# Hybrid decoder step: VectorE's weight splits ahead of the unit waits in expert turns

## The edit

In the gate and up part of a turn, VectorE's split for unit 2f + 2 moves ahead of its wait for the gate unit of f, and the split for unit 2f + 3 moves from behind the product to ahead of the wait for the up unit of f. The waits, the operations and the order on the other engines are the same; the down part keeps its order.

```diff
@@ -2370,15 +2370,15 @@
                 e1 = it + 1 if isinstance(it, int) else (it + 1) % EXPERTS
                 for f in range(GF):
                     af, sg = AFG[:, f % 2, :], SGG[:, f % 2, :]
+                    split_turn(it, 2 * f)
                     dve.wait_ge(sem["unit_done"], it * EU + (base + 2 * f + 1))
                     both(sg, f % 2, "sums_v")
-                    split_turn(it, 2 * f)
+                    split_turn(it, 2 * f + 1)
                     dve.wait_ge(sem["unit_done"], it * EU + (base + 2 * f + 2))
                     both(af, 2 + f % 2, "sums_v")
                     dve.wait_ge(sem["sums_v"], it * (2 * GF) + (2 * f + 2))
                     dve.wait_ge(sem["ssilu_a"], it * GF + (f + 1))
                     tt(af, af, sg, ALU.mult, "saf_v")
-                    split_turn(it, 2 * f + 1)
                     dve.wait_ge(sem["sahi_a"], it * GF + (f + 1))
                     tt(AG[:, f, 1, :], af, AG[:, f, 0, :].bitcast(F32), ALU.subtract, "sglu_v")
                     if f == 3:
```

## What the kernel has to compute

```python
def _swiglu(h, wg, wu, wd):
    return (jax.nn.silu(h @ wg) * (h @ wu)) @ wd

def _moe(h, w_router, b_router, w_g, w_u, w_d):
    logits = (h @ w_router).astype(jnp.float32) + b_router.astype(jnp.float32)
    probs = jax.nn.softmax(logits, axis=-1)
    topv, topi = lax.top_k(probs, TOP_K)
    topv = topv / jnp.sum(topv, axis=-1, keepdims=True)
    gates = jnp.sum(jax.nn.one_hot(topi, N_EXPERTS, dtype=jnp.float32) * topv[..., None], axis=-2)
    y = jnp.zeros(h.shape, jnp.float32)
    for e in range(N_EXPERTS):
        y = y + gates[..., e:e + 1] * _swiglu(h, w_g[e], w_u[e], w_d[e]).astype(jnp.float32)
    return y.astype(h.dtype)
...
    x = x + _moe(h, moe_w_router[j], moe_b_router[j], moe_w_gate[j], moe_w_up[j], moe_w_down[j])
```

## The kernel as it stood

| what | value |
|---|---|
| time, median of 3 runs | 2034.6 us (2034.34 to 2034.68) |
| profiled execution, its own time | 2035.46 us |
| its span in the trace | 2033.7 us |
| TensorE (PE) busy | 1857.6 us, 91% |
| VectorE (DVE) busy | 1181.6 us, 58% |
| ScalarE (ACT) busy | 835.3 us, 41% |
| from one turn's first up sum to the next one's (1520.85 to 1596.66) | 75.8 us |
| ScalarE's copy of the product in a turn (1597.64) | 0.34 us |
| granted TensorE clock, 1350 to 1430 us / 1430 to 1910 us | 0.87 / 1.00 of full speed |

### One profiled run, no edit

The page is one execution under the profiler, slowest core; times in us unless marked ns, Lnnn a source line. Parts: engine busy times, 40 slices in busy tenths (PEclk is TensorE's granted clock), DMA queues, the critical chain, the costliest instruction groups (busy, mean ns, idle before and its releaser), DMA issues.

```text
span 2033.7 us, 35347 instructions
## 1 busy us (share of the span) xinstructions
PE 1857.6 (91%) x14277; PEld 1772.5 (87%) x14277; DVE 1181.6 (58%) x1755; ACT 835.3 (41%) x1276; POOL 186.5 (9%) x226
## 2 busy tenths in 40 slices
PE   5999989897999999989999988969999999999983
PEld 5988887797999999979988878959999999999973
DVE  4765444565333233366744347558788788888773
ACT  5532233434221223246222235235556556556552
POOL 2022200100100000010321001000000000000021
PEclk9999998898999999989999989979999999999995
DMA  5311021122952233222111211238778678778673
GB/s 159 89 42 43 22 75 57 37 66 64 412 200 92 84 91 105 84 66 78 43 32 36 70 57 46 68 117 255 224 248 276 215 247 273 216 247 272 217 220 88
DMA packets 74993, 271.20 MB, mean 133 GB/s; under 512 B 13728, under 2 KB 16176, under 8 KB 72832
## 3 DMA queue, kind: packets, MB, share of 16 engines
q1 hardware_dynamic: 63328, 219.77, 34.1%
q0 software_dynamic: 11552, 49.81, 7.4%
HBM read 234.22 MB, written 35.32 MB: 133 GB/s over the span
## 4 chain that ended last, share of the span: by engine, by line
PE 77%; DVE 11%; ACT 4%; issue 3%; DMA 2%; POOL 1%; DVEq 0%; POOLq 0%; SPq 0%; ACTq 0%
PE ps L647 76%; DVE sb_w_lo L2330 4%; DVE sb_s L1686 2%; DVE sb_afg L2366 1%; ACT sb_s L1205 1%; ACT sb_w_hi L1196 1%; DMA sb_w_raw<-in_wd 1%; DVE sb_s L1694 1%; PE ps L1135 1%; DVE sb_w_lo L1683 1%; POOL sb_y L505 1%; DVE sb_h_lo L1686 0%; ACT sb_ga L1205 0%; DVE sb_gb L1686 0%; PE ps L1125 0%
## 5 line engine op out<-in xcount | busy, mean ns | idle before, releaser
L647 PE MATMUL ps<-sb_h_hi,sb_w_hi 128*128 128x260 f32 x1904 | 557.6, 293 | 25.8 <-DVE sb_h_lo L1686 17.4
L647 PE MATMUL ps<-sb_h_hi,sb_w_lo 128*128 128x260 f32 x1904 | 547.8, 288 | 0.0
L647 PE MATMUL ps<-sb_h_lo,sb_w_hi 128*128 128x260 f32 x1904 | 547.2, 287 | 0.0
L647 PEld LDWEIGHTS ps<-sb_h_hi,sb_w_hi 128*128 128x128 f32 x1904 | 369.6, 194 | 36.9 <-issue 20.8
L647 PE MATMUL ps<-sb_hg,sb_w_hi 128*128 128x320 f32 x1408 | 379.0, 353 | 15.1 <-DVE sb_w_lo L2330 8.3
L1196 ACT ACTIVATE sb_w_hi<-sb_w_raw 128x1024 fp32r<-128x1024 f32 (+2 forms) x141 | 150.6, 1070 | 558.7 <-PE ps L647 558.4
L1619 ACT ACTIVATE sb_w_hi<-sb_w_raw 128x1024 fp32r<-128x1024 f32 (+1 forms) x241 | 276.1, 1146 | 251.7 <-PE ps L647 236.3
L647 PEld LDWEIGHTS ps<-sb_h_lo,sb_w_hi 128*128 128x128 f32 x1904 | 369.4, 194 | 1.2 <-issue 1.0
L647 PEld LDWEIGHTS ps<-sb_h_hi,sb_w_lo 128*128 128x128 f32 x1904 | 369.0, 194 | 0.0
L1683 DVE TENSOR_TENSOR sb_w_lo<-sb_w_raw,sb_w_hi 128x1024 fp32r<-128x1024 f32 (+2 forms) x141 | 177.9, 1262 | 322.9 <-ACT sb_w_hi L1196 322.8
L647 PE MATMUL ps<-sb_hg,sb_w_lo 128*128 128x160 f32 x1408 | 332.0, 236 | 0.0
(11 more groups left out here) (279 smaller groups left out, 2395.4 us busy)
## 6 DMA issues: line engine op xcount, KB each, us to landing
sb_w_raw<-in_wgu SPq DMA_DIRECT2D x223, 512.0 KB, 4.1
sb_w_raw<-in_wd SPq DMA_DIRECT2D x80, 704.0 KB, 6.5
sb_w_raw<-in_wz SPq DMA_DIRECT2D x62, 512.0 KB, 3.5
rows_y<-sb_s POOLq DMA_DIRECT2D x16, 1280.0 KB, 33.3
sb_w_raw<-in_wo SPq DMA_DIRECT2D x16, 384.0 KB, 3.1
rows_y<-sb_x POOLq DMA_DIRECT2D x16, 320.0 KB, 5.6
sb_x<-in_xT SPq DMA_DIRECT2D x8, 260.0 KB, 5.5
rows_h<-sb_rows POOLq DMA_DIRECT2D x5, 416.0 KB, 4.9
```

The costliest lines, as they stand in the source:

```text
L647: return pe.matmul(out, lhsT, rhs, start=start, stop=stop, skip_group_check=True)
```

## Expected

TensorE was taken to set the end, waiting almost only for VectorE's low halves. Net -0.2 us in seven turns and -0.5 us in the first gave about -2 us: 2032.5 us, range 2021 to 2042 us.

## Measured

Run time stayed within half a per cent, down by 0.31%.

The kernel after the change took 2030.37 us (median), the kernel before, in the same series, 2036.83 us: a ratio of 0.9969 (95% interval 0.9961 to 0.9977), some 6 us faster. The profiled execution took 2027.89 us, its span is 2026.2 us (2033.7 before).

The account below looks back on a forecast made before the run.

Parts of the forecast that it names:

- VectorE's cover for the copy: Between product and subtraction: the second split, 1.22 us, covered ScalarE's 0.34 us product copy; moved away, VectorE stands still.
- The round: VectorE's work for one f in the gate and up part: from 3.8 to about 4.3 us, against TensorE's 4.12 us.
- product to subtraction: Within VectorE's work for one f: 0.32 + 0.04 + 0.34 + 0.05 = 0.75 us, standing still for ScalarE's copy.
- The lag of VectorE behind TensorE: In the gate and up part: VectorE becomes the slower engine and falls 0.2 us further behind each f.
- new waits: TensorE, one turn after: 0.5 us at f = 3, 1.5 after selection, 0.35 first down unit, 0.9 last tile; 3.25 us.
- waits of 3.0 us plus some 0.4 us in a turn before: TensorE's waits in a turn before the change, set against 3.25 us after: net -0.2 us in seven turns.
- a slower-clocked first turn: The first expert turn, taken to run at a slower clock and without row copies: a gain of 0.5 us.
- The same: Outcome for the whole kernel: time the same as before, chance 0.41.
- faster: Outcome for the whole kernel: time shorter than before, chance 0.35.
- all that the change can win: TensorE's waits for VectorE's low halves: 3.0 us of a 75.8 us turn, some 24 us over eight turns.
- the row copies make the high part late: At f = 2 ScalarE makes a high half only after two row copies of 2.11 us; f = 3 runs 1.5 us late.
- the handover between ScalarE and VectorE: At the product's copy: 0.1 us more than allowed, over eleven rounds, would give about +1 us a turn, 2041 us.

## Review

### Why the change gained a little, and where the prediction was right and wrong

The main cause: an expert turn is eleven rounds of a gate and an up unit of weights, then the down units, and TensorE needs for each unit the low part of the weights, which VectorE makes (a split). Before, a turn of the loop took 75.82 us and held ten waits of TensorE for VectorE, 4.0 us with 0.07 us for the restart behind each, because each round's second split came only after the up unit and the product of gate and up. The new order removes the short ones, but nothing is left for VectorE to do while ScalarE copies the product: it stands still 0.40 us in every round, its round grows to 4.24 us against 4.12 us of TensorE's, it falls behind, and four longer waits, 3.5 us, take the place of the ten. 0.53 us a turn is left, and 1.5 us in the first turn. That this bare wait is what eats the gain was shown by putting the next round's first split between product and subtraction: a turn took 72.81 us and the kernel 2010 us, 26 us less than before, against 6 us for the change. That both moves are needed was shown by doing one alone: ratios of 0.9993 (0.9983 to 1.0003) with the first, 1.0005 (0.9994 to 1.0016) with the second.

Point by point:

- Forecast: TensorE sets the end and waits for the low halves; the change takes VectorE's cover for the copy away. Right. The round was forecast at 4.3 us and is 4.24 us; product to subtraction was forecast at 0.75 us and is 0.73 us. The lag of VectorE behind TensorE was forecast at 0.2 us a round and is 0.12 us.
- Forecast: new waits of 0.5 us at the fourth round, 1.5 us after the selection of the next tokens, 0.35 us at the first down unit and 0.9 us at its last tile. Right in place and near in size: 0.49, 1.47, 0.45, 0.79 us, 3.2 us against 3.25.
- Forecast: these replace waits of 3.0 us plus some 0.4 us in a turn before. The idle time was right (3.3 us), but this term of the sum was too small, since the list of waits holds only the idle time. Each stop also costs 0.07 us behind it (0.26 instead of 0.185 us to the next matmul): ten times before, four times after, so 0.42 us a turn that the change saves and that was left out. Net it is 0.53 us a turn instead of 0.2.
- Forecast: a slower-clocked first turn, -0.5 us. Wrong step. The granted clock was 1.00 from 1374 us on, and the rounds, at 4.37 us, were long because of the same waits as in the loop (0.18 us each, and 0.07 us behind it). The mean of 0.87 from 1350 to 1430 us came from the start of the stretch alone: 0.50 from 1350 to 1364 us and 0.67 from 1364 to 1374 us. The first turn gained 1.5 us.
- Forecast: about -2 us, 2032.5 us. The way was right, the size by these two terms too small: 1.5 + 7 x 0.53 = 5.2 us, timed 4.7 to 7.9 us. That the sign came out was partly luck: it hung on some 0.2 us a turn between two sums of over 3 us, of which single waits were off by 0.1 us, and what made the gain sure is the restarts that were left out. "The same" was held likelier (0.41) than "faster" (0.35); it was 0.31% faster, clear of the noise. The forecast started from 2034.6 us, the median of three runs; over twenty the kernel before took 2036.83 us.
- Forecast: all that the change can win is the waits of 3.0 us a turn, 24 us. Near, but too low as a bound: with the copy covered as well a turn won 3.0 us (75.82 to 72.81) and the kernel 26 us, with 0.9 us of waits and restarts still left in the turn.
- Forecast: the row copies make the high part late. Right: with ScalarE's row copies cut to 8 of 512 columns a turn took 74.08 instead of 75.29 us.
- Forecast: it would be slower if the handover between ScalarE and VectorE took 0.1 us more than the 0.09 us allowed. It did not: the product ended at 1623.51 us, the subtraction began at 1623.91, and 0.34 us of these 0.40 are the copy itself.

Two pages of the Trainium skill bear on this. The Trainium skill's page "VectorE: DVE Perf Modes", section on the TRN2 errata, has (N + 151) / 0.96 ns for a float32 tensor_tensor add of N elements. For 1024 and 160 elements that gives an estimate of 1.22 and 0.32 us; the trace agrees for the subtraction and the multiplication here, with 1.22 us for a split and 0.32 to 0.33 us for the product. The Trainium skill's page "Perfetto Trace Analysis", section Identifying the Most-Contended Engine, says to optimise first the engine with the highest occupancy, and to judge TensorE's headroom by its weight loads among others. These were busy 72.07 of 75.81 us in a turn before (the matmuls 74.08), VectorE 61.32 us, and still what turned 6 us of gain into 26 was to fill 0.40 us a round in which VectorE stood still. The section Optimization Strategy of that page of the Trainium skill has one find the gaps on the engine in question and what blocks it there, and this does lead to VectorE's order.

What stays open: the clock came to full speed 3.4 us after the first matmul of the expert turns after the change and 6.3 us before. With the product's copy covered, where the work up to there is the same as after the change, it was 6.3 us again, so the order of the work does not explain it; with only the first split moved it was 3.9 us. Nor was it looked into why, in the profile before, the last down unit of the last turn waited 1.34 us for weights that landed late.

### What to carry to other kernels

When an operation is moved out of a place between two steps that another engine joins, ask what it covered there: the wait it leaves bare is paid in every round, and is small beside the operation but not beside the slack. Add up the round of the helper engine, bare waits included, against that of the main engine. Here a helper's round 3% longer (4.24 against 4.12 us) was enough for waits at what stands irregularly in the turn (the row copies, the selection, the first down unit). And count stops as well as idle time: here each stop cost 0.07 us beyond its wait, a quarter more where the wait was 0.27 us.

### What was unexpected

A stop of TensorE cost 0.07 us beyond its wait: the first matmul behind it took 0.41 to 0.42 us instead of 0.35 and the next one started 0.07 us later, at nearly every stop (0.39 us and a little less than 0.07 us at a few), whether the wait was 0.18 or 1.47 us long.

The same two instructions of VectorE lie closer in the first turn than in the loop: from the start of the up unit's sum to the start of the product it takes 0.53 us there (1375.78 to 1376.31) and 0.62 us in a loop turn (1596.66 to 1597.28). The chain that ended last shows a piece of VectorE's sequencer of 0.05 us between the two in the loop (at 1597.19). The difference of 0.09 us is that between the waits before, 0.18 us in the first turn and 0.27 us in the others; what takes the time was not tried.
